# A hybrid mLSTM and attention layer on eight cores: norm sums as bf16 matmuls, gate sums over the whole array, the sigmoid one step later

## The chip, the cores and the metric

The kernel runs on the 8 NeuronCores of one Trainium2 chip. Every core runs the same program on its own data, and no core waits for another. The metric is the device time in microseconds of the slowest core. Three runs of the kernel before took 1842.62, 1843.7 and 1846.68 us, median 1843.7 us.

Each core has a matrix engine (TensorE, PE in the profile; its weight loads are listed as PEld), a vector engine (VectorE, DVE), a scalar engine (ScalarE, ACT), GpSimd (POOL) and SyncE (SP), which here only issue DMAs. Each engine works through its own queue in order, and semaphores order the engines against each other.

## The reference, cut to what matters

One layer of a streaming encoder. The prompt is 4 sequences of 8192 tokens with 1024 channels, and 8 more sequences of 32 tokens are the samples. Per token:

```python
h  = rmsnorm(x, g1) * (1 + sc1) + sh1
z  = h @ w_in                      # mLSTM q, k, v, o, i, f and attention q, k, v
log_f = log_sigmoid(f + b_f); log_i = i + b_i
# mLSTM over chunks: b = cumsum(log_f); m_t is the running maximum of b + m and b - b_s + log_i
h_m  = rmsnorm(num / max(|den|, exp(-m_t)), g_m) * sigmoid(o)
attn = banded attention, softmax with sinks
x  = x + ga1 * (concat(h_m, attn) @ w_out)
h2 = rmsnorm(x, g2) * (1 + sc2) + sh2
x  = x + ga2 * (relu(h2 @ w_up)**2 @ w_down)
```

with `rmsnorm(x, g) = x * rsqrt(mean(x*x) + eps) * g`. The states of the mLSTM (C, n and the maximum m, one value for each of 4 heads) and the last keys and values are outputs too.

## The kernel before

A sequence is split over two cores; the second core first runs over the first half's tokens, 8 tiles of 512, to bring the mLSTM state up to date (the state stage, up to about 240 us). The activations are kept with channels on the partitions: `xb`, `xr`, `hT`, `h2T` are [128 partitions, 8, tokens]. All five queues are written out by hand in one order, and nothing else schedules them.

After the state stage comes the main loop, `for k in range(NBLK + 6)` with NBLK = 32: block k = 0 is the sample (32 tokens), blocks 1 to 32 are 128 prompt tokens each. Block k runs the mixer of its own tokens, the output projection and second norm of block k-1, and the input norm of block k+2. Between these pieces, at 16 places, `ffn(k, x)` puts groups of the feed-forward of an earlier tile of 512 tokens: from k = 6 on, four blocks work through one tile, 32 groups of up projection (two blocks) and 32 of down projection (two blocks); a group is eight matmuls of 512 columns. Blocks 2 to 5 run the sample's feed-forward. In these the weights, loaded as fp32 and cast, are also written back to memory in bf16, 16 slabs of 1 MB (`load_sl`, `store_sl` on GpSimd's queue); the prompt's feed-forward reads them from there (`load_slab` on SyncE's queue).

The pieces that matter here:

- *Norm sums.* ScalarE squares the tokens (L636 and L626), VectorE sums 8 channels per partition (`r1` L963, `r2` L1209, into `rs1`, `rs2`), and TensorE sums over the partitions with an fp32 matmul against ones (`n1` L249, `n2` L255). ScalarE makes the reciprocal root from it (Ln, then Exp). n1 stands just before the attention scores `lg` in a block, n2 behind the projection `akvg`.
- *Gates.* `gates_z` adds the bias; ScalarE forms the log of the forget gate (`gates_ln`, into `lf`); TensorE sums it causally and in total (`gates_a`, L345 and L346); VectorE forms the sources (`gates_nf`, into `A12`); TensorE transposes them to 4 partitions (`gates_b`, L351); VectorE takes their maximum, the running maximum and its update on 4 partitions (`gates_m`, five instructions); TensorE spreads it to all partitions by a matmul of 4 rows with ones (`gates_c`, L355); VectorE and ScalarE form the exponentials (`gates_g`, `gates_e`). gates_c stands at the start of the next block.
- *Attention and mix.* `ex(k, 0..3)` are four exponentials of the scores on ScalarE, each multiplied by a table on VectorE (`pm`). The numerator of the mLSTM (`num`, L389 and L390) takes the PSUM banks that the first two exponentials free. `gate_sig` are the second and third of the three ScalarE steps of the output gate's sigmoid; `mix` needs the result and, through `den`, `ssq` and `fac`, the numerator. Behind `mix` VectorE does `gates_z` for the next block.
- *Second norm.* `h2` multiplies with the reciprocal root; in every fourth block (the last of a tile) eight scalings by gain and shift follow at once, in front of `gates_nf` and of the attention's normalisation `pvn`.

Nearly all instructions of VectorE and ScalarE are recorded under one line of a helper (L941, L946, L951, L956, L961, and L612 for ScalarE), so tiles tell them apart: `sb_PmA` are the exponentials, `sb_Eo` the output gate, `sb_A` the gate sources, `sb_lf` the log gates.

Of the kernel before, what the change touches and what calls it, by code (L numbers as in the profile page):

```python
# [13 lines left out]
KC = 8  # L14
# [10 lines left out]
       ("gkt", 128), ("sinks", 8), ("gmo", 4), ("stm", 1), ("stnT", 4), ("w_g", 64))  # L25
# [4 lines left out]
def build_program(NM, NP):  # L30
# [31 lines left out]
    with es:  # L62
# [38 lines left out]
        ChatS = uT[:, 28:31, :].rearrange("p a b -> p (a b)").bitcast(F32)[:, 0:516].rearrange("p (h v) -> p h v", v=129)  # L101
        knS = uT[0:TS, 31, 0:256].bitcast(F32)
# [4 lines left out]
        rs1 = sb("rs1", [128, 128], F32); rs2 = sb("rs2", [128, 128], F32)  # L107
        qT = sb("qT", [128, 4, 128], BF16); kT = sb("kT", [128, 4, 128], BF16)
# [4 lines left out]
        knf = sb("knf", [128, 128], F32); vf = sb("vf", [128, 128], F32)  # L113
# [47 lines left out]
        def mu_of(k):  # L161
            return muS if k == 0 else mu
# [36 lines left out]
        def tensor_program(e):  # L199
# [45 lines left out]

            def n1(i_, T):
                e.wait_ge(S("d_r1"), i_ + 1)
                pb = ring(("n1", i_), "a_rs1", 2 * i_ + 1)
                e.matmul(pb[:, 0:T], lhsT=ones_f[:, :], rhs=rs1[:, 0:T], start=True, stop=True).then_inc(S("p_n1"), 1)  # L249
# [91 lines left out]
            def gates_a(k):  # L341
                T = Tk(k)
                e.wait_ge(S("a_g"), 2 * k + 2)
                pb = ring(("gt", k), "d_gt", 10 * k + 10)
                e.matmul(pb[0:T, 0:4], lhsT=maskT[0:T, 0:T], rhs=lf[0:T, 0, :], start=True, stop=True)  # L345
                e.matmul(pb[0:4, 4:5], lhsT=lf[0:T, 0, :], rhs=ones_f[0:T, 0:1], start=True, stop=True).then_inc(S("p_nf"), 1)  # L346

            def gates_b(k):
                T = Tk(k)
                e.wait_ge(S("d_gt"), 10 * k + 3)  # L350
                e.transpose(out=bank(place[("gt", k)])[0:4, 128:128 + T], in_=A12[0:T, 0:4], identity=ident_f[0:T, 0:T]).then_inc(S("p_at"), 1)  # L351

            def gates_c(k):
                e.wait_ge(S("d_gt"), 10 * k + 8)
                e.matmul(bank(place[("gt", k)])[:, 256:264], lhsT=ones_f[0:4, :], rhs=RH[:, :], start=True, stop=True).then_inc(S("p_mb"), 1)  # L355
# [180 lines left out]
            gates_a(0)  # L536
            pstate(NPT - 1)
# [70 lines left out]
        def scalar_program(e):  # L608
# [12 lines left out]
            def sq1(i_, x, T):  # L621
                sq_free()
                act(sqf[:, 0:8 * T].rearrange("p (t c) -> p c t", c=KC), x, AF.Square, "a_sq1")
                last["sq"] = ("d_r1", i_ + 1)
# [7 lines left out]
            def sq2(k):  # L632
# [4 lines left out]
                last["sq"] = ("d_r2", k + 1)  # L637
# [238 lines left out]
            for k in range(NBLK + 6):  # L876
# [46 lines left out]
                if k < NBLK:  # L923
                    e.wait_ge(S("d_gt"), 10 * (k + 1) + 1)
# [14 lines left out]
        def vector_program(e):  # L939
# [22 lines left out]

            def r1(i_, T):  # L963
# [3 lines left out]
                red(rs1[:, 0:T], sqf[:, 0:8 * T].rearrange("p (t c) -> p t c", c=KC), ALU.add, "d_r1")  # L967
# [104 lines left out]
            def gates_nf(k):  # L1072
                T = Tk(k)
                e.wait_ge(S("p_nf"), k + 1)
                g = bank(place[("gt", k)])
                cp(A12[0:T, 4:8], g[0:T, 0:4], "d_gt")
                e.wait_ge(S("d_gt"), 10 * k + 2)
                tt(A12[0:T, 0:4], gz[0:T, 0, 0:4], A12[0:T, 4:8], ALU.add, "d_gt")

            def gates_m(k):  # L1080
                T = Tk(k)
                m = mu_of(k)
                e.wait_ge(S("p_at"), k + 1)
                g = bank(place[("gt", k)])
                red(bm[:, :], g[0:4, 128:128 + T], ALU.max, "d_gt")
                e.wait_ge(S("d_gt"), 10 * k + 4)
                tt(M4[:, :], bm[:, :], m[:, :], ALU.max, "d_gt")
                e.wait_ge(S("d_gt"), 10 * k + 5)
                ts(RH[:, 0:4], ident_f[0:4, 0:4], M4[:, 0:1], ALU.mult, "d_gt")
                ts(RH[:, 4:8], ident_f[0:4, 0:4], m[:, 0:1], ALU.mult, "d_gt")  # L1090
                e.wait_ge(S("d_gt"), 10 * k + 7)
                tt(m[:, :], M4[:, :], g[0:4, 4:5], ALU.subtract, "d_gt")

            def gates_g(k):
                T = Tk(k)
# [626 lines left out]
```

## Time and profile before

| | |
|---|---|
| runs, median | 1843.7 us (1842.62 to 1846.68) |
| the profiled execution | 1838.68 us |
| its span (core 5, the slowest; others from 1831.2) | 1837.1 us |
| mean granted clock of TensorE, core 5 | 0.966 |
| busy: PE, DVE, ACT, POOL | 92%, 53%, 45%, 5% |
| chain that ended last | PE 78%, DMA 7%, DVE 5%, ACT 5%, issue 3% |
| state stage and blocks 0 to 1 | to about 310 us |
| blocks 2 to 5 (sample's feed-forward) | to about 440 us |
| blocks 6 to 31 | 440 to about 1640 us |

A clock of 1.00 is 2.4 GHz, 0.50 is 1.2 GHz; a value between is a mixture over the stretch. In a timeline a row merges neighbouring instructions of one kind: start, length, engine, line, operation, tiles, shapes, count; what stands in brackets is the idle time just before it and what ended it. The length of a matmul row holds the modelled end of a pipelined instruction, so what one costs the queue is read from its start to the start of the next row. Busy shares are over the whole span and hide that the stages differ.

### The profile page before, as it was taken

What the parts mean: (1) busy time and instruction counts of PE and PEld (TensorE: products, weight loads), DVE (VectorE), ACT (ScalarE), POOL (GpSimd) and SP (SyncE); (2) the same over time, 40 slices, a digit from 0 to 9 for tenths busy, and PEclk for the clock granted to TensorE, in tenths of its full rate; (3) what the DMA queues carried; (4) which work ended last, traced back from release to release, by engine and by line L of the source; (5) the groups of instructions that cost most, each with busy time, mean ns of one, the idle gap of its engine ahead of it and who ended that gap; (6) DMA issues with size and microseconds to landing.
All of it is one profiled execution on the core that took longest, in us unless ns stands there. A gap on an engine that the chain in (4) does not pass through costs nothing.

```text
span 1837.1 us, 38422 instructions; the slowest of 8 cores (1831.2 to 1837.1 us)
## 1 busy us (share of the span) xinstructions
PE 1688.6 (92%) x13649; PEld 988.1 (54%) x13649; DVE 970.0 (53%) x2637; ACT 818.0 (45%) x1532; POOL 96.3 (5%) x180
## 2 busy tenths in 40 slices
PE   1689968788999999999999999999999999999997
PEld 0345535665555555555555555555555555555443
DVE  4267566766555465555555555555555555543210
ACT  4568534554543354345434543454345434442210
POOL 2210011110000000000000000000000000000000
PEclk9999987788999999999999999999999999999999
DMA  9899676797223522342234223422342234224543
GB/s 198 198 212 207 144 123 196 145 220 210 104 104 132 170 99 101 132 171 100 100 132 168 102 101 133 167 102 103 128 172 103 104 127 161 93 93 144 186 154 122
DMA packets 49545, 260.09 MB, mean 142 GB/s; under 512 B 5712, under 2 KB 9712, under 8 KB 25680
## 3 DMA queue, kind: packets, MB, share of 16 engines
q1 hardware_dynamic: 25872, 172.79, 27.6%
q0 software_dynamic: 23488, 84.84, 20.1%
q8 instruction: 116, 1.90, 0.4%
q14 instruction: 69, 0.57, 0.1%
HBM read 260.99 MB, written 34.48 MB: 161 GB/s over the span
## 4 chain that ended last, share of the span: by engine, by line
PE 78%; DMA 7%; DVE 5%; ACT 5%; issue 3%; POOL 1%; DVEq 0%; ACTq 0%; POOLq 0%; SPq 0%
PE psp L461 22%; PE psp L483 22%; PE psp L235 13%; PE psp L445 6%; PE psp L317 6%; DMA sb_h2T<-w_ada 2%; DMA wdn_s<-sb_fs 2%; ACT sb_uT L612 2%; DMA wdn_s<-sb_uT 1%; ACT sb_Eo L612 1%; DMA sb_fs<-wup_s 1%; PE psp L435 1%; PE psp L413 1%; DMA sb_xr<-xp 1%; PE psp L425 1%
## 5 line engine op out<-in xcount | busy, mean ns | idle before, releaser
L461 PE MATMUL psp<-sb_h2T,sb_fs 128*128 128x512 bf16 x2048 | 472.9, 379 | 0.9 <-DMA sb_fs<-wup_s 0.9
L483 PE MATMUL psp<-sb_uT,sb_fs 128*128 128x512 bf16 x2048 | 471.4, 379 | 0.0
L483 PEld LDWEIGHTS psp<-sb_uT,sb_fs 128*128 128x128 bf16 x2048 | 193.4, 98 | 205.2 <-issue 2.7
L461 PEld LDWEIGHTS psp<-sb_h2T,sb_fs 128*128 128x128 bf16 x2048 | 192.9, 98 | 205.2 <-issue 4.6
L612 ACT ACTIVATE sb_uT<-psp 128x512 bf16<-128x512 f32 x288 | 172.3, 598 | 240.4 <-PE psp L461 224.2
L951 DVE SCALAR_TENSOR_TENSOR sb_xr<-psp,sb_modT,sb_xr 128x128 f32<-128x128 f32 (+1 forms) x320 | 120.0, 426 | 278.9 <-PE psp L445 154.2
L235 PE MATMUL psp<-sb_win,sb_hT 128*128 128x512 bf16 (+3 forms) x1056 | 235.5, 369 | 7.9 <-ACT sb_PmA L612 7.4
L941 DVE TENSOR_TENSOR sb_uT<-sb_uT 128x512 bf16<-128x512 bf16 x256 | 108.3, 423 | 205.4 <-ACT sb_uT L612 203.8
L235 PEld LDWEIGHTS psp<-sb_win,sb_hT 128*128 128x128 bf16 (+1 forms) x1056 | 105.1, 101 | 115.1 <-issue 21.3
L612 ACT ACTIVATE sb_sq<-sb_xr 128x1024 f32<-128x1024 f32 x48 | 99.0, 2063 | 120.9 <-DVE sb_rs L961 92.8
L445 PEld LDWEIGHTS psp<-sb_PmA,sb_wout 128*128 128x128 bf16 x2112 | 121.2, 98 | 13.2
L317 PE MATMUL psp<-sb_hT,sb_win 128*128 128x128 bf16 (+1 forms) x2112 | 126.9, 218 | 0.7 <-DVE sb_G L941 0.5
L445 PE MATMUL psp<-sb_PmA,sb_wout 128*128 128x128 bf16 (+1 forms) x2112 | 126.7, 218 | 0.0
L235 PE MATMUL psp<-sb_win,sb_uT 128*128 128x512 bf16 (+1 forms) x520 | 125.6, 397 | 0.0
L317 PEld LDWEIGHTS psp<-sb_hT,sb_win 128*128 128x128 bf16 x2112 | 120.1, 98 | 8.4 <-issue 2.0
L612 ACT ACTIVATE sb_Eo<-psp 128x512 f32<-128x512 f32 (+1 forms) x66 | 39.6, 600 | 168.8 <-PE psp L235 168.8
L1533 POOL DMA_DIRECT2D ym<-sb_xr x64 | 34.7, 542 | 1312.1 <-DVE sb_xr L951 1299.8
L612 ACT ACTIVATE sb_PmA<-psp,sb_rks 128x512 bf16<-128x512 f32 (+1 forms) x130 | 86.5, 678 | 18.0 <-PE psp L413 17.9
L961 DVE TENSOR_REDUCE sb_rs<-sb_sq 128x128 f32<-128x1024 f32 (+1 forms) x66 | 78.4, 1188 | 22.7 <-ACT sb_sq L612 22.7
L235 PEld LDWEIGHTS psp<-sb_win,sb_uT 128*128 128x128 bf16 x520 | 51.6, 102 | 60.2 <-issue 10.9
L612 ACT ACTIVATE sb_kT<-psp 128x512 bf16<-128x512 f32 (+1 forms) x33 | 19.4, 588 | 116.7 <-PE psp L317 116.7
L612 ACT ACTIVATE sb_sq<-sb_xb 128x1024 f32<-128x1024 f32 x32 | 66.0, 2064 | 0.0
(214 smaller groups left out, 1755.6 us busy)
## 6 DMA issues: line engine op xcount, KB each, us to landing
sb_fs<-wup_s SPq DMA_DIRECT2D x64, 1024.0 KB, 4.9
sb_fs<-wdn_s SPq DMA_DIRECT2D x64, 1024.0 KB, 5.3
sb_xr<-xp SPq DMA_DIRECT2D x8, 2048.0 KB, 14.5
sb_xb<-xmb SPq DMA_DIRECT2D x32, 512.0 KB, 6.7
ym<-sb_xr POOLq DMA_DIRECT2D x64, 256.0 KB, 4.5
sb_xr<-xm POOLq DMA_DIRECT2D x12, 1024.0 KB, 7.8
sb_fs<-w_ada POOLq DMA_DIRECT2D x24, 256.0 KB, 20.3
sb_h2T<-w_ada POOLq DMA_DIRECT2D x24, 256.0 KB, 20.7
```

Source lines behind the costliest of these rows:

```text
L235: i = e.matmul(pb[0:T, 0:ncols], lhsT=src[:, kc, :], rhs=win[:, kc, c0:c0 + ncols], start=(kc == 0), stop=(kc == KC - 1))
L317: i = e.matmul(pb[:, h * 128:h * 128 + T], lhsT=win[:, kc, c0 + h * 128:c0 + (h + 1) * 128], rhs=hTk(k)[:, kc, :], start=(kc == 0), stop=( ...
L413: i = e.matmul(o, lhsT=kTs[ks][r0:r0 + 64, kv, 0:Tb], rhs=qTs[r0:r0 + 64, 2 * kv:2 * kv + 2, 0:T], start=True, stop=True)
L425: i = e.matmul(pa[0:T, g * 65:(g + 1) * 65], lhsT=Pm[2 * kv + ti][0:Tb, g * 128:g * 128 + T], rhs=vsw[ks][0:Tb, kv, :], start=(ti == 0), s ...
L445: i = e.matmul(pb[:, cc * 128:cc * 128 + T], lhsT=wout[:, kc, c * 128:(c + 1) * 128], rhs=mixT[:, kc, 0:T], start=(kc == 0), stop=(kc == K ...
L461: i = e.matmul(pb, lhsT=fs[q % 2][:, kc, (s % 4) * 128:(s % 4 + 1) * 128], rhs=h2T[u % 2][:, kc, :], start=(kc == 0), stop=(kc == KC - 1))
L483: i = e.matmul(pb, lhsT=w[:, j, :], rhs=uT[:, j, :], start=(j == 0), stop=(j == 31))
L612: i = e.activation(out=out, in_=in_, func=func, **kw)
L941: i = e.tensor_tensor(out=out, in0=a, in1=b, op=op)
L951: i = e.scalar_tensor_tensor(out=out, in0=a, scalar=s, in1=b, op0=op0, op1=op1)
L961: e.tensor_reduce(out=out, in_=a, axis=AX.X, op=op).then_inc(S(sem), 1)
L1533: e.dma_start(out=ym_d[u, c], in_=xr[u % 2][:, c, :]).then_inc(S("st_ya" if c < 4 else "st_yb"), 16)
```

## The change

- `n1` and `n2` become three accumulating bf16 matmuls against bf16 ones. VectorE splits the fp32 sum into three bf16 parts (`split`: cast, subtract, cast, subtract). The parts lie in `Pm[3]` and `mixB`. The tile of squares is released after the sum, ahead of the split.
- The total of the log forget gate is formed on all 128 partitions (lhsT = ones [T, 128]). The sources lie in a tile `GA` [128, 128], all of which is transposed; the maximum over tokens goes to `BM` [128, 1], and a second transpose, with BM's column repeated 128 times, puts the four maxima on every partition. The running maximum lives replicated in `GA[:, 8:12]`; VectorE's steps on 4 partitions go. For block 0, `mu_rep` replicates the state stage's value once.
- `gate_sig` moves behind `ex(k, 1)`.
- The scalings of `h2` become `h2g`, behind `gates_nf` and `pvn`.
- Small tiles move into other tiles' unused columns; the cached values load into `uT`'s.

```diff
 def n2(k):
-    e.matmul(pb[:, 0:T], lhsT=ones_f[:, :], rhs=rs2[:, 0:T], start=True, stop=True).then_inc(S("p_n2"), 1)
+    for s in range(3):
+        i = e.matmul(pb[:, 0:T], lhsT=ones_b[:, :], rhs=rb2[:, s, 0:T], start=(s == 0), stop=(s == 2))
+    i.then_inc(S("p_n2"), 1)
...
 def gates_a(k):
     e.matmul(pb[0:T, 0:4], lhsT=maskT[0:T, 0:T], rhs=lf[0:T, 0, :], start=True, stop=True)
-    e.matmul(pb[0:4, 4:5], lhsT=lf[0:T, 0, :], rhs=ones_f[0:T, 0:1], start=True, stop=True).then_inc(S("p_nf"), 1)
+    e.matmul(pb[:, 4:8], lhsT=ones_f[0:T, :], rhs=lf[0:T, 0, :], start=True, stop=True).then_inc(S("p_nf"), 1)
 def gates_b(k):
-    e.transpose(out=bank(place[("gt", k)])[0:4, 128:128 + T], in_=A12[0:T, 0:4], identity=ident_f[0:T, 0:T])
+    e.transpose(out=bank(place[("gt", k)])[:, 128:128 + T], in_=GA[0:T, :], identity=ident_f[0:T, 0:T])
 def gates_c(k):
-    e.matmul(bank(place[("gt", k)])[:, 256:264], lhsT=ones_f[0:4, :], rhs=RH[:, :], start=True, stop=True)
+    e.transpose(out=bank(place[("gt", k)])[:, 256:384], in_=BM[:, 0:1].to_broadcast([128, 128]), identity=ident_f[:, :])
...
+def mu_rep():
+    e.wait_ge(S("d_gtp"), 11 * (NPT - 1) + 8)
+    e.wait_ge(S("d_bm"), 1)
+    e.transpose(out=ring(("mur",), "d_flag", 2)[:, 0:128], in_=BM[:, 0:1].to_broadcast([128, 128]), identity=ident_f[:, :]).then_inc(S("p_mur"), 1)
...
+def split(dst, src, sem, done):
+    n = nsp[sem]
+    nsp[sem] = n + 3
+    cp(dst[0], src, sem)
+    e.wait_ge(S(sem), n + 1)
+    tt(src, src, dst[0], ALU.subtract, sem)
+    e.wait_ge(S(sem), n + 2)
+    cp(dst[1], src, sem)
+    e.wait_ge(S(sem), n + 3)
+    tt(dst[2], src, dst[1], ALU.subtract, done)
...
 def r2(k):
-    red(rs2[:, 0:T], sqf[:, 0:8 * T].rearrange("p (t c) -> p t c", c=KC), ALU.add, "d_r2")
+    red(rs2[:, 0:T], sqf[:, 0:8 * T].rearrange("p (t c) -> p t c", c=KC), ALU.add, "d_q2")
+    e.wait_ge(S("d_q2"), k + 1)
+    split([rb2[:, s, 0:T] for s in range(3)], rs2[:, 0:T], "d_s2", "d_r2")
...
 def gates_m(k):
-    red(bm[:, :], g[0:4, 128:128 + T], ALU.max, "d_gt")
-    tt(M4[:, :], bm[:, :], m[:, :], ALU.max, "d_gt")
-    ts(RH[:, 0:4], ident_f[0:4, 0:4], M4[:, 0:1], ALU.mult, "d_gt")
-    ts(RH[:, 4:8], ident_f[0:4, 0:4], m[:, 0:1], ALU.mult, "d_gt")
-    tt(m[:, :], M4[:, :], g[0:4, 4:5], ALU.subtract, "d_gt")
+    red(BM[0:4, :], bank(place[("gt", k)])[0:4, 128:128 + T], ALU.max, "d_gt")
 def gates_g(k):
-    cp(A12[:, 8:12], g[:, 260:264], "d_gt")
-    tt(G[:, 0:12]..., A12[:, 0:12]..., g[:, 256:260]..., ALU.subtract, "d_gt")
+    tt(MR[:, :], g[:, 256:260], GA[:, 8:12], ALU.max, "d_gt")
+    tt(G[:, 0:12]..., GA[:, 0:12]..., MR[:, :]..., ALU.subtract, "d_gt")
+    tt(mu_to(k), MR[:, :], g[:, 4:8], ALU.subtract, "d_gt")
...
 # ScalarE, main loop
-    gate_sig(k)
     ex(k, 1)
+    gate_sig(k)
...
 # VectorE, main loop
     gates_nf(k + 1)
     pvn(k)
+    h2g(k - 1)
```

## Rows read from the trace of the kernel before

**Rows 1.** Stretches: window, length, busy us (instructions) by engine, granted clock, DMA share, GB/s.
```profile
440.00:1650.00 1210.00, 1190.69 (x9399) 699.46 (x9400) 663.67 (x1853) 548.48 (x1085) 33.02 (x61) 1.00 0.35 123
...
310.00:320.00 10.00, 10.00 (x139) 8.86 (x138) 3.75 (x12) 4.64 (x9) 0.00 (x0) 0.83 0.01 2
320.00:330.00 10.00, 6.87 (x81) 4.13 (x78) 6.87 (x12) 6.87 (x10) 0.05 (x1) 1.00 0.00 0
```

**Rows 2.** TensorE's waits from 440 to 1650 us: total us, times, longest.
```profile
PE psp L389 <- ACT sb_PmA L612: 11.3, 14, 0.8
PE psp L351 <- DVE sb_A L941: 6.4, 6, 1.3
```

**Rows 3.** The chain that ended last, in order of time: start, us.
```profile
396.85 31.05 DMA wdn_s<-sb_fs
427.96 12.07 DMA sb_fs<-wup_s
```

**Rows 4.** TensorE's timeline: an up block, the next up block, a down block.
```profile
1027.14 0.38 PE L255 MATMUL psp<-sb_rs,sb_ones_f 128*128 128x128 f32 x2
1027.36 1.89 PE L461 MATMUL psp<-sb_h2T,sb_fs 128*128 128x512 bf16 x8
1029.09 0.35 PE L345 MATMUL psp<-sb_lf,sb_cst 128*128 128x4 f32 x2
1029.37 0.19 PE L346 MATMUL psp<-sb_ones_f,sb_lf 128*4 128x1 f32 x2
1029.49 0.66 PE L425 MATMUL psp<-sb_vsw,sb_PmA 128*128 128x65 bf16 x16
...
1033.56 0.27 PE L351 MATMUL psp<-sb_cst,sb_A 128*4 128x128 f32 x1
1033.66 3.62 PE L461 MATMUL psp<-sb_h2T,sb_fs 128*128 128x512 bf16 x16
1037.12 1.89 PE L235 MATMUL psp<-sb_win,sb_hT 128*128 128x512 bf16 x8
1038.94 0.38 PE L355 MATMUL psp<-sb_RH,sb_ones_f 4*128 4x8 f32 x2
1039.25 0.40 PE L435 MATMUL psp<-sb_ident_b,sb_qn 128*128 128x128 bf16 x4
...
1075.50 0.35 PE L345 MATMUL psp<-sb_lf,sb_cst 128*128 128x4 f32 x2
...
1171.93 0.27 PE L351 MATMUL psp<-sb_cst,sb_A 128*4 128x128 f32 x1 [1.35 <-DVE sb_A L941]
```

**Rows 5.** VectorE's timeline in the first of these up blocks and the down block.
```profile
1022.19 0.43 DVE L941 TENSOR_TENSOR sb_PmA<-sb_PmA,sb_tblB 128x512 bf16<-128x512 bf16 x1 [1.40 <-ACT sb_PmA L612]
...
1023.47 0.42 DVE L941 TENSOR_TENSOR sb_PmA<-sb_PmA,sb_tblA 128x512 bf16<-128x512 bf16 x1
1023.81 0.15 DVE L956 COPY sb_st<-psp 128x4 f32<-128x4 f32 x1
1024.07 0.16 DVE L951 SCALAR_TENSOR_TENSOR sb_st<-sb_st 128x4 f32<-128x4 f32 x1
...
1168.11 2.67 DVE L946 TENSOR_SCALAR sb_h2T<-sb_h2T,sb_gam,sb_modT 128x512 bf16<-128x512 bf16 x8
```

**Rows 6.** ScalarE's timeline in both up blocks.
```profile
1020.16 1.35 ACT L612 ACTIVATE sb_Eo<-sb_Eo 128x512 f32<-128x512 f32 x2
1021.42 0.67 ACT L612 ACTIVATE sb_PmA<-psp,sb_rks 128x512 bf16<-128x512 f32 x1
...
1022.47 0.69 ACT L612 ACTIVATE sb_PmA<-psp,sb_rks 128x512 bf16<-128x512 f32 x1
...
1075.04 0.21 ACT L612 ACTIVATE sb_lf<-sb_lf 128x4 f32<-128x4 f32 x1
```

**Rows 7.** VectorE's groups by form: busy us, mean ns.
```profile
L956 DVE CAST sb_ident_b<-sb_cst 128x128 bf16<-128x128 f32 x1 | 0.2, 227 | 4.5 <-DMA sb_cst<-cst 4.5
L941 DVE TENSOR_TENSOR sb_knf<-sb_knf,sb_cst 128x128 f32<-128x128 f32 x1 | 0.3, 292 | 0.1
```

More of the change, by code:

```diff
@@ L248, in n1 @@
                 pb = ring(("n1", i_), "a_rs1", 2 * i_ + 1)
-                e.matmul(pb[:, 0:T], lhsT=ones_f[:, :], rhs=rs1[:, 0:T], start=True, stop=True).then_inc(S("p_n1"), 1)
+                for s in range(3):
+                    i = e.matmul(pb[:, 0:T], lhsT=ones_b[:, :], rhs=rb1[:, s, 0:T], start=(s == 0), stop=(s == 2))
+                i.then_inc(S("p_n1"), 1)
             def n2(k):
@@ L254, in n2 @@
                 pb = ring(("n2", k), "a_rs2", 2 * k + 1)
-                e.matmul(pb[:, 0:T], lhsT=ones_f[:, :], rhs=rs2[:, 0:T], start=True, stop=True).then_inc(S("p_n2"), 1)
+                for s in range(3):
+                    i = e.matmul(pb[:, 0:T], lhsT=ones_b[:, :], rhs=rb2[:, s, 0:T], start=(s == 0), stop=(s == 2))
+                i.then_inc(S("p_n2"), 1)
             def n1p(t):
@@ L343, in gates_a @@
                 e.wait_ge(S("a_g"), 2 * k + 2)
-                pb = ring(("gt", k), "d_gt", 10 * k + 10)
+                pb = ring(("gt", k), "d_gt", 7 * k + 7)
                 e.matmul(pb[0:T, 0:4], lhsT=maskT[0:T, 0:T], rhs=lf[0:T, 0, :], start=True, stop=True)
-                e.matmul(pb[0:4, 4:5], lhsT=lf[0:T, 0, :], rhs=ones_f[0:T, 0:1], start=True, stop=True).then_inc(S("p_nf"), 1)
+                e.matmul(pb[:, 4:8], lhsT=ones_f[0:T, :], rhs=lf[0:T, 0, :], start=True, stop=True).then_inc(S("p_nf"), 1)
             def gates_b(k):
                 T = Tk(k)
-                e.wait_ge(S("d_gt"), 10 * k + 3)
-                e.transpose(out=bank(place[("gt", k)])[0:4, 128:128 + T], in_=A12[0:T, 0:4], identity=ident_f[0:T, 0:T]).then_inc(S("p_at"), 1)
+                e.wait_ge(S("d_gt"), 7 * k + 3)
+                e.transpose(out=bank(place[("gt", k)])[:, 128:128 + T], in_=GA[0:T, :], identity=ident_f[0:T, 0:T]).then_inc(S("p_at"), 1)
             def gates_c(k):
-                e.wait_ge(S("d_gt"), 10 * k + 8)
-                e.matmul(bank(place[("gt", k)])[:, 256:264], lhsT=ones_f[0:4, :], rhs=RH[:, :], start=True, stop=True).then_inc(S("p_mb"), 1)
+                e.wait_ge(S("d_gt"), 7 * k + 4)
+                e.transpose(out=bank(place[("gt", k)])[:, 256:384], in_=BM[:, 0:1].to_broadcast([128, 128]), identity=ident_f[:, :]).then_inc(S("p_mb"), 1)
+            def mu_rep():
+                e.wait_ge(S("d_gtp"), 11 * (NPT - 1) + 8)
+                e.wait_ge(S("d_bm"), 1)
+                e.transpose(out=ring(("mur",), "d_flag", 2)[:, 0:128], in_=BM[:, 0:1].to_broadcast([128, 128]), identity=ident_f[:, :]).then_inc(S("p_mur"), 1)
             def scores(k):
@@ L623, in sq1 @@
                 act(sqf[:, 0:8 * T].rearrange("p (t c) -> p c t", c=KC), x, AF.Square, "a_sq1")
-                last["sq"] = ("d_r1", i_ + 1)
+                last["sq"] = ("d_q1", i_ + 1)
             def rstd1(i_, T):
@@ L636, in sq2 @@
                 act(sqf[:, 0:8 * T].rearrange("p (t c) -> p c t", c=KC), x2v(k), AF.Square, "a_sq2")
-                last["sq"] = ("d_r2", k + 1)
+                last["sq"] = ("d_q2", k + 1)
             def rstd2(k):
@@ L966, in r1 @@
                     e.wait_ge(S("d_h1"), i_)
-                red(rs1[:, 0:T], sqf[:, 0:8 * T].rearrange("p (t c) -> p t c", c=KC), ALU.add, "d_r1")
+                red(rs1[:, 0:T], sqf[:, 0:8 * T].rearrange("p (t c) -> p t c", c=KC), ALU.add, "d_q1")
+                e.wait_ge(S("d_q1"), i_ + 1)
+                split([rb1[:, s, 0:T] for s in range(3)], rs1[:, 0:T], "d_s1", "d_r1")
             def h1(i_, x, dst, T):
@@ L1220, in h2 @@
                     tt(h2s[:, :, :], x2v(0), rs2[:, 0:T].unsqueeze(1).to_broadcast([128, KC, T]), ALU.mult, "d_h2")
-                    e.wait_ge(S("d_h2"), 1)
-                    e.wait_ge(S("d_gam"), 2)
-                    for c in range(KC):
-                        ts(h2s[:, c, :], h2s[:, c, :], gam[:, 1, 1, c:c + 1], ALU.mult, "d_h2s" if c == KC - 1 else None, s2=modT[:, 24 + c, 1:2], op1=ALU.add)
                     return
@@ L1232, in h2, with h2g @@
                 tt(h2T[tl % 2][:, :, b * 128:(b + 1) * 128], x2v(k), rs2[:, :].unsqueeze(1).to_broadcast([128, KC, 128]), ALU.mult, "d_h2")
-                if b == 3:
+            def h2g(k):
+                tl, b = divmod(k - 1, 4)
+                if k == 0:
+                    e.wait_ge(S("d_h2"), 1)
+                    e.wait_ge(S("d_gam"), 2)
+                    for c in range(KC):
+                        ts(h2s[:, c, :], h2s[:, c, :], gam[:, 1, 1, c:c + 1], ALU.mult, "d_h2s" if c == KC - 1 else None, s2=modT[:, 24 + c, 1:2], op1=ALU.add)
+                elif b == 3:
                     e.wait_ge(S("d_h2"), k + 1)
@@ L1368, in vector_program @@
             gates_g(0)
+            e.wait_ge(S("p_mur"), 1)
+            ts(GA[:, 8:12], bank(place[("mur",)])[:, 0:4], flag[:, 0:1], ALU.mult, "d_flag")
             kr(0, TS, 3)
@@ L1444, in vector_program @@
                         e.memset(vsw[0][:, :, 64:65], 1.0)
+                if end:
+                    h2g(k - 1)
                 ffn(k, 13)
```

82 lines of the change are left out of this document (44 added, 38 removed).

## The prediction

> **What bounds the kernel now.** I read the stretches first, then TensorE's waits, then the timelines of three blocks. From 440 to 1650 us TensorE is busy 1190.69 of 1210.00 us at granted clock 1.00 [rows 1]: this stage, blocks k = 6 to 31, is a packed TensorE queue, and whatever leaves that queue leaves the time. Its idle time is nearly all two waits: 14 times the numerator matmul (L389) for ScalarE's exponentials, 11.3 us, and 6 times the gate transpose (L351) for VectorE, 6.4 us [rows 2]. Of the 26 blocks 14 run the up projection beside the mixer (k = 6, 7, 10, 11, ... 31) and 12 the down projection; the 14 waits are one in each up block, the 6 are in every second down block. Before 440 us DMA decides: a 31.05 us store of rewritten FFN weights from 396.85 and a 12.07 us reload from 427.96 end at 440.03 on the chain of waits [rows 3].
>
> **The change, part by part, in the stage from 440 to 1650 us.**
>
> *Running maximum (gates_c).* The 4-row matmul L355 starts at 1038.94, though the 8 matmuls of 512 columns before it (0.216 each, as the eight from 1027.36 to 1029.09 show) began at 1037.12 and end at 1038.85, and its successor starts at 1039.25 [rows 4]: 0.09 gap and 0.31, 0.40 in all. The new full-array transpose streams 128 fp32 columns in one pass, as L351 does in 0.10 (1033.56 to 1033.66). I take 0.11: -0.29, 26 times, -7.5 us. Upper end: if the weight load shows, 0.11 more. The new operand is read with stride 0, which no row shows; the same ends.
>
> The Trainium skill (TensorEngine Tiling (Array Packing), Key Properties) says that a change of tiling mode drains TensorE. L355's 0.09 agrees; L351, in a 4-column tile, starts where its predecessor ends and costs one pass, so there the trace does not. The sum goes by the rows.
>
> *Norm sums.* The fp32 sum L255 takes 0.22 (1027.14 to 1027.36) [rows 4]; three bf16 matmuls of 128 columns are three times 0.056 (a fourth of the 0.216 of a 512-column one), 0.17: -0.05 for each of the two norms, -0.10 a block. In the 12 down blocks this is -1.2 us; in the up blocks it precedes a wait that ends later anyway (below), so 0 there.
>
> *Gate sums (gates_a).* The second sum L346 loads 4 columns and takes 0.12 (1029.37 to 1029.49). The new one has L345's shape, two fp32 passes of 4 columns with 128 columns of weights; L345 took 0.28 here [rows 4], and an fp32 pair of 128-column passes 0.22. I take 0.21: +0.09, 26 times, +2.3 us; ends 0 and +0.16 (+4.2).
>
> The Trainium skill (TensorE: Matmul & The Clock Gate, LDWEIGHTS) has the load cost go by columns, 128/1.2 = 107 ns against 3 for 4 columns: against this change in the second sum and in both transposes. By it alone two unhidden loads would cost 26 times 0.21, 5.6 us more. L255, with the same 128 fp32 weight columns in each pass, takes no longer than its two streams: the load lies under the matmuls before it.
>
> *Gate transpose (gates_b).* One fp32 pass before and after: 0; upper end one more pass, 0.11, or +2.8 us.
>
> *h2's scaling behind the gates.* In every second down block VectorE does eight scalings, 2.67 us from 1168.11, ahead of the gate sums; L351 then waits 1.35 in that block [rows 4, 5]. Moved behind pvn, they release the transpose 2.67 us earlier, more than the wait, so all 6.4 us go [rows 2]. Their own reader, the next tile's first up matmul, stands in the next block, and pvn's reader behind the block's last groups. The wait is half of what is taken away, so I keep one value: -6.4.
>
> *Sigmoid behind the second exponential.* ScalarE does the pair Eo (1.35) at 1020.16, then the second exponential at 1021.42 to 1022.09, then the third at 1022.47 [rows 6]. L389 waits for the second; 1.26 earlier it no longer waits (0.81, 14 times). But the next thing is late: the gate sum L345 waits for the logarithm of the gates. In the next up block that ended at 1075.25 and L345 started at 1075.50 [rows 4, 6], at its limit already; at 1029.09 the queue reached it just in time. What comes between is VectorE's chain (third table product, denominator, mix, gate bias). The third product starts at 1023.47 because the second (1022.19), the state update and a square stand before it [rows 5]; with these done early it starts at the third exponential's end, 1022.47 + 0.69 + 0.10 = 1023.26. So the chain gains 0.21, and where the queue had not waited at L345 a little more. I take 0.3 of the 0.81: 14 times, -4.2 us. L345 should now wait about 0.6 in each up block. Ends: 0 and -11.3.
>
> *Splitting the sums on VectorE.* Each sum gains four dependent steps. Casting 128x128 fp32 to bf16 took 227 ns and an fp32 product of that size 292 [rows 7]; a dependent step starts 0.10 after the end of the one before (1023.81 to 1024.07 for 0.15) [rows 5]. So 2(0.23 + 0.10) + 2(0.29 + 0.10) = 1.44 us, twice a block. Queued behind them are the squares, the query scaling, the masked scores (first split) and the first table product and h1 (second). All end before a ScalarE product that they meet: VectorE sits idle 1.40 us just before the second table product [rows 5], and in TensorE's order three groups of eight 512-column matmuls (1.73 each) stand between the scores and the first reader of the scaled query, with the norm sum just before it. Cost 0; without this cover up to the part of 1.44 that exceeds 1.40 on the gate chain, plus any unforeseen lengthening: I allow +0.3 in each up block, +4.2. The maximum's five VectorE steps become one and the final ones two to three: off the path.
>
> **Before 440 us.** In blocks 0 and 1 the sums are on the path: three splits of 1.44 are 4.3 us against two sigmoid pairs of 1.35 [rows 6], the scaling of h2 and a shorter gate step. I take 0, plus or minus 4. The extra memsets, the replicated maximum (one transpose) and the cache load into another tile move no more bytes and stand beside the first weight loads or in this 4. From 330 us on, DMA fixes the first FFN matmul [rows 3], so a wait saved there gives nothing. After 1650 us nothing changes.
>
> **Sum.** -7.5 - 1.2 + 2.3 - 6.4 - 4.2 = -17.0 us. The profiled execution took 1838.68 us, hence 1821.7. It lies 5.0 us under the median of the runs shown, 1843.7; what is timed is compared with that: 1843.7 - 17.0 = 1826.7 us.
>
> **Rivals.** (1) *The gate wait takes nearly all, or fp32 loads show*: the sigmoid's 4.2 is 0 and gates_a costs 4.2: gain 10.9, with the gate transpose's 2.8 too 8.1; about 1834. For: L345 is at its limit. Against: the third product does start earlier. (2) *The gate chain moves up with the numerator*: all 11.3 is gained, 24 us, 1820. For: denominator and mix need the numerator. Against: the third exponential, whose place on ScalarE is unchanged, stands before them. (3) *Each small tile drains the array*: leaving the 4-column tiles saves two switches of 0.09 for each of L346 and L351, 26 times, 9.4 us: 1817. L351's missing gap speaks against it. The Trainium skill (TensorEngine Tiling (Array Packing), Key Properties) states it for every change of mode. (4) *Slower: the clock.* The first FFN matmul comes a fixed DMA chain after block 2, which runs at 310 to 330 us at clock 0.83 and 1.00 [rows 1]. If the longer waits for the split sums before it leave the clock at its lower level, 1.2 GHz, those 20 us take 10(0.83/0.5 - 1) + 10 = 16.6 us more; with rival 1's 8.1 that is +8.5: 1852. It decides from a loss over 8 us there, a granted clock under about 0.65. Against: the clock rises there now after waits of the same kind. (5) *The pieces eat each other*: the gate chain comes 0.3 later (+4.2 instead of -4.2, so 8.6 gained), fp32 loads show (4.7 less), the early stage takes 4: nothing left, 1844.
>
> **How the numbers follow.** Forecast 0.42, rival 1 0.23, 2 0.16, 3 0.05, 4 0.07, 5 0.07. Faster by over 0.2% (3.7 us, about what a measurement of this kernel can tell from no change) are the forecast and rivals 1 to 3: 0.86; within it 0.07; slower 0.07. The range leaves out rival 4 and the far parts of 3 and 5: 1813 to 1840 us, the early stage's 4 us included. The forecast's own range is 1820 to 1832.
>
> **What would show it.** Right: the maximum's transpose at 0.11 without a gap; L389's and L351's waits gone in the full-speed stage; a new wait of about 0.6 us at L345 in up blocks; the second gate sum at 0.21; first FFN matmul at 440 us, give or take 4. Wrong: waits of TensorE for the split sums after 440 us, no wait at L345 (rival 2) or one over 0.9 (rivals 1, 5), or a lower clock in 310 to 330 us.

## The result, and the profile after

The changed kernel takes 1829.3 us (median of 4 runs, 1828.31 to 1831.78), 0.991 of the kernel before (95% interval 0.9892 to 0.9929): 16.6 us less by the ratio, where 17.0 were forecast for a time of 1826.7 us. The sum came out; several of its terms did not, and their errors nearly cancel, so that the total is this near is partly luck. The profiled execution took 1828.84 us, its slowest core 1827.3.

The stretches first (window, length, busy us and instructions of TensorE, its weight loads, VectorE, ScalarE, GpSimd, then granted clock, DMA share, GB/s):

```profile
310.00:320.00 10.00, 9.56 (x112) 7.02 (x113) 6.60 (x27) 4.14 (x10) 0.00 (x0) 0.80 0.14 44
320.00:330.00 10.00, 8.39 (x96) 5.68 (x93) 6.38 (x18) 5.59 (x6) 0.00 (x0) 1.00 0.00 0
...
440.00:450.00 10.00, 3.67 (x15) 1.79 (x16) 1.80 (x6) 1.24 (x2) 0.00 (x0) 0.51 0.93 307
440.00:1650.00 1210.00, 1196.42 (x9524) 704.34 (x9525) 706.22 (x1998) 549.37 (x1089) 33.57 (x62) 1.00 0.39 126
```

Against [rows 1] the clock of 310 to 330 us is as it was. What is new is 440 to 450 us: TensorE is busy 3.67 of 10 us, at about half the clock. TensorE's waits from 440 to 1650 us (engine, line, what it waited for: total us, times, longest) show what stands there:

```profile
PE psp L477 <- DMA sb_fs<-wup_s: 6.1, 1, 6.1
PE psp L242 <- ACT sb_PmA L629: 3.9, 14, 0.5
PE psp L366 <- DVE sb_BM L978: 2.0, 1, 2.0
PE psp L356 <- issue: 1.1, 5, 0.3
PE psp L356 <- ACT sb_lf L629: 1.0, 2, 0.5
PE psp L242 <- DVE sb_xb L973: 0.4, 1, 0.4
```

The two waits of [rows 2] are gone. In their place are 14 short ones at L242, the keys-and-gates matmul, one in each up block; a few at the gate sum L356; and 6.1 us, once, at the first FFN matmul L477. The chain of waits (start, us) shows what that one waited for:

```profile
370.98 35.61 DMA wdn_s<-sb_uT
...
408.16 27.84 DMA wdn_s<-sb_fs
436.06 11.37 DMA sb_fs<-wup_s
```

Against [rows 3] the second store starts 11 us later, and the reload ends at 447.43 instead of 440.03. TensorE's timeline of an up block answers to [rows 4]:

```profile
1024.44 1.06 PE L242 MATMUL psp<-sb_win,sb_hT 128*128 128x264 bf16 x8 [0.26 <-ACT sb_PmA L629]
1025.34 0.33 PE L265 MATMUL psp<-sb_mixB,sb_ones_b 128*128 128x128 bf16 x3
1025.51 1.89 PE L477 MATMUL psp<-sb_h2T,sb_fs 128*128 128x512 bf16 x8
1027.51 0.35 PE L356 MATMUL psp<-sb_lf,sb_cst 128*128 128x4 f32 x2
1027.73 0.36 PE L357 MATMUL psp<-sb_lf,sb_ones_f 128*128 128x4 f32 x2
1027.95 0.65 PE L441 MATMUL psp<-sb_vsw,sb_PmA 128*128 128x65 bf16 x16
...
1035.56 1.89 PE L242 MATMUL psp<-sb_win,sb_hT 128*128 128x512 bf16 x8
1037.29 0.27 PE L366 MATMUL psp<-sb_cst,sb_BM 128*128 128x128 f32 x1
1037.40 0.39 PE L451 MATMUL psp<-sb_ident_b,sb_qn 128*128 128x128 bf16 x4
```

Read it by starts. The norm sum L265 now takes 0.17 (1025.34 to 1025.51), the second gate sum L357 0.22, and the maximum's transpose L366 0.11, with no gap: the eight matmuls before it take their 1.73. The FFN group from 1025.51 also takes 1.73 and ends its turn at 1027.24, but L356 starts at 1027.51: 0.27 of waiting that the waits view does not list. (Starts here mean: what an instruction or a group costs is read from its start to the next start, and what exceeds its usual turn is a gap.) The waits at L242 are longer by starts too: 0.43 in 13 of 14 up blocks on core 5, where the view has 0.28.

### The profile page after: what moved, and what is told of

The parts are those of the page before. It is cut to its first block, busy times and chain, and to the rows that moved or that the text cites. A ratio compares the mean times of both kernels' runs of the same rounds, so it can differ in the third digit from the quotient of the medians.

```text
span 1827.3 us, 38861 instructions; the slowest of 8 cores (1817.5 to 1827.3 us)
## 1 busy us (share of the span) xinstructions
PE 1675.5 (92%) x13683; PEld 982.3 (54%) x13683; DVE 1016.2 (56%) x2805; ACT 814.8 (45%) x1532; POOL 96.8 (5%) x180
## 4 chain that ended last, share of the span: by engine, by line
PE 77%; DMA 9%; ACT 5%; DVE 4%; issue 4%; POOL 1%; DVEq 0%; ACTq 0%; POOLq 0%; SPq 0%
PE psp L499 24%; PE psp L477 20%; PE psp L242 14%; PE psp L461 6%; PE psp L328 6%; DMA sb_h2T<-w_ada 2%; DMA wdn_s<-sb_uT 2%; ACT sb_uT L629 2%; DMA wdn_s<-sb_fs 2%; ACT sb_PmA L629 1%; DMA sb_fs<-wup_s 1%; PE psp L441 1%; DMA sb_xr<-xp 1%; PE psp L429 1%; DMA sb_fs<-wdn_s 1%
## 5 line engine op out<-in xcount | busy, mean ns | idle before, releaser
L477 PE MATMUL psp<-sb_h2T,sb_fs 128*128 128x512 bf16 x2048 | 474.5, 380 | 7.6 <-DMA sb_fs<-wup_s 7.6
L477 PEld LDWEIGHTS psp<-sb_h2T,sb_fs 128*128 128x128 bf16 x2048 | 192.4, 98 | 212.2 <-issue 13.6
L242 PE MATMUL psp<-sb_win,sb_hT 128*128 128x512 bf16 (+3 forms) x1056 | 231.2, 364 | 19.1 <-ACT sb_PmA L629 18.5
L242 PEld LDWEIGHTS psp<-sb_win,sb_hT 128*128 128x128 bf16 (+1 forms) x1056 | 103.1, 100 | 127.2 <-issue 35.2
L242 PE MATMUL psp<-sb_win,sb_uT 128*128 128x512 bf16 (+1 forms) x520 | 126.8, 399 | 0.0
L242 PEld LDWEIGHTS psp<-sb_win,sb_uT 128*128 128x128 bf16 x520 | 51.6, 103 | 61.1 <-issue 12.6
```

What stands on the lines that cost most here:

```text
L242: i = e.matmul(pb[0:T, 0:ncols], lhsT=src[:, kc, :], rhs=win[:, kc, c0:c0 + ncols], start=(kc == 0), stop=(kc == KC - 1))
L477: i = e.matmul(pb, lhsT=fs[q % 2][:, kc, (s % 4) * 128:(s % 4 + 1) * 128], rhs=h2T[u % 2][:, kc, :], start=(kc == 0), stop=(kc == KC - 1))
```

## Where the time went

From the starts of all eight cores I take two stretches for each kernel: the *lead*, from the last 128x8 gate matmul of the state stage (at about 220 us) to the first FFN matmul, and the *main stage*, from there to the last token matmul (`tokmm`). The rest, to the last TensorE instruction, has medians of 164 to 165.5 us. Medians over the cores:

| kernel | ratio to before (95%) | median us | lead | main stage |
|---|---|---|---|---|
| before | | 1843.7 | 219.1 | 1218.1 |
| changed | 0.9910 (0.9892 to 0.9929) | 1829.3 | 224.8 | 1200.1 |
| sig_alone | 0.9973 (0.9962 to 0.9984) | 1838.45 | 220.9 | 1216.3 |
| h2g_alone | 0.9959 (0.9945 to 0.9973) | 1837.15 | 219.2 | 1212.8 |
| gates_alone | 0.9959 (0.9943 to 0.9975) | 1835.87 | 219.7 | 1212.5 |
| no_split | 0.9901 (0.9879 to 0.9922) | 1826.48 | 216.7 | 1202.4 |
| late_split | 0.9878 (0.9855 to 0.9902) | 1819.35 | 216.3 | 1199.9 |
| sig_undone | 0.9934 (0.9917 to 0.9951) | 1829.05 | 225.3 | 1202.5 |
| fourth_exp_first | 1.0054 (1.0036 to 1.0072) | 1852.15 | 222.8 | 1222.6 |
| late_split_bias | 0.9845 (0.9819 to 0.9871) | 1814.06 | 218.1 | 1192.3 |
| three_edits | 0.9831 (0.9814 to 0.9848) | 1809.57 | 215.5 | 1192.1 |
| four_edits | 0.9836 (0.9806 to 0.9867) | 1811.81 | 215.3 | 1192.9 |

So in these executions the change gained 18.0 us in the main stage and lost 5.7 ahead of it, 12.3 together, where all runs give 16.6 by the ratio and 14.4 by the medians: the profiled execution of the kernel before was itself 5.0 us under its median. The main stage agrees within 1.3 us between the cores of these two executions. The lead does not, and a difference of two us in it need not be the edit's: `sig_alone` has 1.8 more than the kernel before, although its TensorE comes 1.5 us earlier to block 5 (counted as below). The loss differs by core: the lead was 217.9 to 220.3 before and is 222.1 to 227.1 after. The main stage holds 1.7 us of it: eight matmuls that took 1.89 us at its start before take 3.57 on most cores after. Without them it gained 19.7. The main stage of the other kernels holds this slow start on some cores and not on others.

## The experiments

**Each part by itself.** First the sigmoid's move, in the kernel before:

```diff
 ex... in ScalarE's order
-gate_sig(k)
 ex(k, 1)
+gate_sig(k)
 ffn(k, 9)
```

> The kernel before with one edit: the sigmoid's two steps stand behind the second exponential. Theory A (the prediction's step): the numerator's wait (0.81 us, 14 times, 11.3 in all) goes, and the gate sum (L345) waits about 0.5 us longer in each up block instead; gain 4.2 us, about 1839.5. Theory B (from the trace of the changed kernel): what is late next is the fourth exponential, which frees the bank of the keys-and-gates matmul (L235, 264 columns): about 0.28 us there, 14 times, and some 2 us at the gate sum; gain about 5.3 us, 1838.4. The two differ little in time and clearly in the waits between 440 and 1650 us. Rival C: the gate chain moves up with the numerator and nothing is late: gain 11.3 us, 1832.4.

Gain 5.0 us by the ratio (2.9 to 7.0). Rival C falls. The waits from 440 to 1650 us, here of core 2, tell A from B:

```profile
PE psp L351 <- DVE sb_A L941: 6.4, 6, 1.3
PE psp L461 <- DMA sb_fs<-wup_s: 6.0, 1, 6.0
PE psp L235 <- ACT sb_PmA L612: 4.1, 14, 0.5
PE psp L345 <- ACT sb_lf L612: 0.6, 2, 0.3
```

The numerator's wait is gone, and L235 for the fourth exponential stands in its place: theory B. What releases L235 is not a value but a bank: the logits that the fourth exponential reads lie in it. By starts (core 5) the numerator's gaps were 13.6 us, more than the 11.3 of the view; 6.5 are back at L235 and some 3.3 at the gate sum, so 3.8 are gained in the main stage. The slow start of the stage, told at the end, takes 1.7 of this back on five of the eight cores.

h2's scalings in the kernel before: `h2` leaves out its last loop, and a new `h2g(k - 1)` runs it behind `pvn(k)`.

> The kernel before with one edit: h2's eight scalings stand behind the gate sums and the window's normalisation. Theory: the gate transpose's wait (L351, 6.4 us in six blocks) goes whole, gain 6.4 us, about 1837.3. Rival: the scalings now delay the first up matmul of the next tile or the maximum's step, so that a wait of the same kind stands there: no gain, 1843.7.

Gain 7.6 us by the ratio (5.0 to 10.1), which holds the 6.4. The waits of L351 are gone and no other came behind the first FFN matmul; the theory stands. (By starts the six gaps ahead of L351 were 1.17 to 1.51, together 7.4 us, and all are gone.) Ahead of the first FFN matmul the slowest core waits 6.2 us for the weights.

The gate sums and transposes over the whole array, as the changed kernel with all other parts undone (the edit in short):

```diff
-n1, n2: three bf16 matmuls of ones_b with the split sum
+n1, n2: one fp32 matmul of ones_f with rs1 or rs2, no split
-ex(k, 1); gate_sig(k)
+gate_sig(k); ex(k, 1)
-h2g(k - 1) behind pvn(k)
+h2g(k - 1) behind h2(k - 1)
```

> The changed kernel with the norm sums in fp32 again and the sigmoid and h2's scalings in their old places: what is left is the gate sums and transposes over the whole array and the maximum on all partitions. Theory (the account of the queue's slots in the changed kernel's trace): maximum's step 8.2 to 2.8 us and the gap ahead of it 2.4 gone, gate sums 9.2 to 10.5: gain 6.5 us, about 1837.2. Rival 1 (prediction's terms): -7.5 and +2.3, 5.2 us, 1838.5. Rival 2 (it is this part that costs in the early blocks, 0 to 2, where the gate chain is on the path): the first FFN matmul comes later than 440 us and the gain is 3 or less, over 1840.

Gain 7.6 us by the ratio (4.6 to 10.5). The lead stays within 0.6 us, so rival 2 falls; theory and rival 1 are too near to each other for the time, and the account below decides for the theory. The three parts together make 20.2 us by the ratios, where the changed kernel with all four gains 16.6. The intervals are too wide to show from this that the fourth part, the splits, costs; the next run tests it.

**The splits.** The first two lines of the last diff alone, in the changed kernel:

> The changed kernel with both norm sums as one fp32 matmul again, without the splits on VectorE. Theory (the splits are what makes the early blocks late): the first FFN matmul comes some 4 us earlier, at about 440 us on the median core and without a wait of over 2 us for its weights, while from 440 to 1650 us the two sums cost 2.7 us more; in all 1 to 3 us faster than the changed kernel, about 1827. Rival (the late first FFN matmul is not from the splits, but from the DMA of that execution or another part of the change): it stays at 442 to 448 us, and the time is 2.7 us longer, about 1832.

The lead falls by 8.1 us, the main stage grows by 2.3. The theory stands, but not its saying that no wait over 2 us would be left: TensorE waits 4.5 us for the first FFN weights (median; 8.0 on the slowest core), hardly more than the 4.1 (median) of the changed kernel: the DMA chain came earlier nearly as much as TensorE did, and the wait between them stayed. The time is only 1.7 us less by the ratio, within the intervals. TensorE's waits from 225 to 440 us show the place; first the kernel before, then the changed one:

```profile
PE psp L235 <- ACT sb_PmA L612: 7.4, 6, 1.7
PE psp L389 <- ACT sb_PmA L612: 7.3, 6, 1.8
...
PE psp L413 <- ACT sb_Eo L612: 5.8, 4, 1.5
...
PE psp L249 <- DVE sb_rs L961: 2.1, 2, 1.3
```

```profile
PE psp L242 <- ACT sb_PmA L629: 14.6, 6, 2.9
PE psp L257 <- DVE sb_PmA L958: 12.1, 7, 2.9
PE psp L356 <- ACT sb_lf L629: 10.5, 7, 3.4
```

The norm sum (L249, now L257) waits 12.1 instead of 2.1 us for VectorE, and takes the place of L413's 5.8 behind it. The numerator's 7.3 us are gone too, and the keys-and-gates matmul waits 14.6 instead of 7.4; what the sigmoid's move is worth here is told by `sig_undone` below. If this is right, the splits should be left out where TensorE waits for them, and kept where its queue is full (the edit in short):

```diff
 def n1(i_, T):
+    if i_ < 8: wait for d_q1; one fp32 matmul of ones_f with rs1; return
 def n2(k):
+    if k < 5: wait for d_q2; one fp32 matmul of ones_f with rs2; return
 (r1 and r2 return ahead of split() in the same blocks)
```

> The changed kernel with the norm sums in fp32 and unsplit while TensorE still waits for them (first sum up to block 7, second up to block 4), split and in bf16 from there. Theory (the splits cost on the path of blocks 0 to 5 and pay only in the packed stage): first FFN matmul as in the kernel without splits, 217 us after the last adaLN-gate matmul instead of 225 (medians over the cores), and from there to the last token matmul 1200 us as in the changed kernel instead of 1202.4: about 6 to 8 us less than the changed kernel, 1822. Rival (the first FFN matmul is set by DMA, which the splits only happened to meet late): the wait for its weights grows by what is saved, 1827 or more.

(Its "last adaLN-gate matmul" is a wrong name for the state stage's last gate matmul, from which the lead is counted.) Lead 216.3, main stage 1199.9: both as the theory has them, and the time is 10 us lower (1819.35; by the ratios 5.9 us, the intervals just overlap). The rival's wait did not grow on the median core (4.1 to 3.7 us), but on the slowest the first FFN matmul still waits 8.3 us for its weights.

**The sigmoid in the changed kernel.** The diff of `sig_alone` the other way round:

> The changed kernel with the sigmoid's two steps ahead of the second exponential again. Theory (trace of the changed kernel: of the numerator's 11.3 us some 5.8 came back as waits for the fourth exponential and for the logarithm of the gates): the numerator waits 11 us again, the new waits go, 5.5 us longer than the changed kernel and about 1 more in blocks 0 to 5: 1835.5. Rival 1 (the prediction's 4.2): 1833.5. Rival 2 (the sigmoid alone gained 5.0 only because something else was not yet moved, and is worth the whole 11.3 beside the other parts): 1840.

The waits did what the theory says:

```profile
PE psp L405 <- ACT sb_PmA L629: 11.2, 14, 0.8
...
PE psp L356 <- issue: 0.3, 1, 0.3
```

But the main stage is only 2.4 us longer, not 5.5. Theory and both rivals had the size too large. By starts on core 5, the new waits are 0.43 (L242) and about 0.3 more than without the move (L356) in each up block, against 0.96 at the numerator: 0.2 is left, 14 times. By the ratios it is 4.4 us, with overlapping intervals; I go by the starts. The lead is 0.5 us longer, although TensorE itself comes 3.4 us later in block 5 (below).

**What is late after the sigmoid.** The wait at L242 names the fourth exponential. It was put earlier:

```diff
 ex(k, 2)
-ssq(k)
 ffn(k, 10)
 ex(k, 3)
+ssq(k)
 fac(k)
```

> The changed kernel with ScalarE's fourth exponential ahead of the numerator's squares. Theory: the wait at the keys-and-gates matmul (L242 for sb_PmA, 4.0 us in 14 up blocks) is for the bank that this exponential frees, and goes; 4 us less, about 1825. Rival 1: the squares come 0.6 us later, and with them the denominator, the mix and the gate bias on VectorE: the gate sum (L356) waits 0.3 to 0.6 us more in each up block, 1829 to 1834. Rival 2 (the fourth exponential waits for its logits, not for its place): nothing moves.

Rival 1, but dearer than it said: slower than the kernel before. L242's wait is gone, and in its place stands

```profile
PE psp L356 <- ACT sb_lf L629: 22.4, 14, 1.9
```

VectorE's timeline in one up block says why:

```profile
1028.69 0.69 DVE L978 TENSOR_REDUCE sb_cst<-sb_sq 128x4 f32<-128x512 f32 x1 [1.01 <-ACT sb_sq L629]
...
1029.94 0.42 DVE L958 TENSOR_TENSOR sb_PmA<-sb_PmA,sb_tblB 128x512 bf16<-128x512 bf16 x1
1030.44 1.12 DVE L968 SCALAR_TENSOR_TENSOR sb_qn<-psp,sb_cst,sb_Eo 128x128 bf16<-128x128 f32 x4
1031.81 0.16 DVE L958 TENSOR_TENSOR sb_gz<-psp,sb_cst 128x8 f32<-128x8 f32 x1
```

VectorE stands 1.01 us for the numerator's squares. Behind it in the queue is everything up to the gate bias `sb_gz`, for which the logarithm and then L356 wait. The bias needs nothing of this: its matmul L242 began at 1028.40 and its successor at 1029.30. It is only queued behind the mix (`sb_qn`).

That is not all of the 22.5 us by which the main stage is longer. By starts on core 5 the gaps ahead of the gate sum grow from 5.1 to 24.5 us and L242's 6.3 go, which makes 13.1. Another 8.5 are the clock: in six places on this core, six or seven on every core, the granted clock falls to 0.50, the lower level of 1.2 GHz, shortly after the longer wait, and a group of eight takes some 3.2 us instead of 1.73. One of them (TensorE's timeline, then the stretches from 656 us with the clock behind the instruction counts):

```profile
660.28 1.89 PE L477 MATMUL psp<-sb_h2T,sb_fs 128*128 128x512 bf16 x8
663.85 0.36 PE L356 MATMUL psp<-sb_lf,sb_cst 128*128 128x4 f32 x2 [1.67 <-ACT sb_lf L629]
...
664.88 3.45 PE L477 MATMUL psp<-sb_h2T,sb_fs 128*128 128x512 bf16 x8
```

```profile
656.00:664.00 8.00, 6.33 (x37) 3.26 (x35) 5.71 (x22) 4.62 (x15) 0.00 (x0) 1.00 0.31 112
665.00:668.00 3.00, 3.00 (x10) 1.08 (x8) 2.54 (x9) 0.11 (x1) 0.00 (x0) 0.50 0.45 186
```

In no other profiled execution here does the clock fall between 455 and 1640 us, on any core.

So the bias was moved ahead of the mix, alone and with the fourth exponential, on top of late splits:

```diff
 pm(k, 3)
+gates_z(k + 1)    # from k = 1 on; before, behind ffn(k, 11)
 mix(k)
```

> The changed kernel with late splits and with the gate bias ahead of the mix on VectorE; the fourth exponential stays behind the numerator's squares. With it the four combinations of these two moves are there. Theory (the gate sum L356 waits because the bias stands behind the mix, the keys-and-gates matmul L242 because of the fourth exponential, each by itself): L242's 4.0 us stay, what TensorE waits ahead of the gate sum shrinks from some 0.3 us a block to 0; 3 to 4 us less than with late splits alone, about 1816. Rival (the bias is late because the matmul that it reads is late, 0.43 us a block): nothing is gained by this move alone, 1819.4; only the two moves together gain.

> The changed kernel with late splits, the fourth exponential ahead of the numerator's squares, and the gate bias ahead of the mix on VectorE. Theory: the late splits' 6 to 8 us, the 4.0 us at the keys-and-gates matmul and the 2.1 us at the gate sum (L356) all go: about 1817. Rival: VectorE reaches the gate bias before the keys-and-gates matmul has ended and stands there, so that the mix and what follows it comes late and a wait appears at another matmul (the window's sums, the transposes of the mix): 1822 or more.

The bias alone: main stage 1192.3, and by starts on core 5 the gap ahead of the gate sum is 0.00 in all 14 up blocks (0.27 to 0.54 with late splits alone), while L242 keeps its 4.0. The rival falls. Both moves: main stage 1192.1, the time 1809.57 us. Of the waits between 440 and 1650 us this is left:

```profile
PE psp L366 <- issue: 0.9, 5, 0.2
PE psp L242 <- DVE sb_xb L983: 0.4, 1, 0.4
PE psp L366 <- ACT sb_lf L639: 0.3, 1, 0.3
```

(L366 is the gate sum in this kernel.) L242's wait is gone. The two moves do not add up: by starts some 0.27 came back ahead of the gate sum, 3.8 us in all, for the 6.3 that went at L242. The two medians hide what is left of this, as four cores of the bias alone had no slow start of the stage; in the times the intervals overlap. The forecast of 1817 was 7 us too long. The exponential's new place, which made the main stage 22.5 us longer by itself, costs nothing of the kind once the bias no longer hangs on what stands behind it.

A last move put the gates' logarithm on ScalarE ahead of the eviction that stood before it:

> The three edits, and the gates' logarithm on ScalarE ahead of the squared-relu eviction that stood before it. Theory: of the 0.28 us that TensorE still idles ahead of the gate sum in each of 14 up blocks some 0.15 goes, 2 us less: about 1807.5. Rival: ScalarE stands at the logarithm for the gate bias and evicts the up group later, whose bank TensorE then waits for: 1810 or more.

By starts on core 5 the gaps ahead of the gate sum halve (3.8 to 1.8 us), but the main stage is 1192.9: nothing gained. `three_edits` has the lowest time, 1.7% under the kernel before (0.9831); its interval overlaps those of `late_split_bias` and `four_edits`.

## Why the prediction was right, and where it was wrong

The account of the main stage is made on the same core 5 in both kernels (1219.1 to 1199.4 us): start-to-start times summed by operation, and gaps by starts.

| term | predicted | measured |
|---|---|---|
| maximum's step | -7.5 | -7.8: 8.2 to 2.8, and 2.4 of gaps ahead of it gone |
| norm sums | -1.2 | -2.7: 13.6 to 10.9 |
| gate sums | +2.3 | +0.9: second 3.2 to 5.8, first 6.0 to 4.7, window's sums behind 13.1 to 12.7 |
| gate transpose | 0 | 0: 2.8 to 2.8 |
| h2's scalings | -6.4 | -7.4 (6.4 in the waits view) |
| sigmoid | -4.2 | -2.4 (sig_undone), -3.1 in this account: 13.6 gone, 6.3 and 4.2 come |
| splits after 440 us | 0 | 0: no wait for them; late_split against no_split shows the sums' 2.5 gained |
| before 440 us | 0, plus or minus 4 | +5.7 (median lead) and +1.7 of clock behind it |

The terms of this stage, 1.1 us of smaller gains (a wait of 0.8 ahead of L413 that is gone, 0.3 behind the maximum's step) and 1.5 us lost to the slow start on this core make the -19.7 measured.

*Right.* The maximum, the gate transpose and the cover over the splits after 440 us, each with the duration forecast, and the scalings, whose wait went whole as forecast; the view from which it was sized lists 1.0 us too little. The clock of 310 to 330 us did not fall (rival 4), and the early loss did not eat the gain (rival 5).

*Norm sums, mis-sized.* The step let the 14 up blocks gain nothing, since a wait behind would end later anyway. Both sums are 0.05 shorter in all 26 blocks, and the wait behind did not grow by it: by starts L242 waits 6.6 us without the splits and 6.3 with late splits, the gate sum 4.6 and 4.7. The exponential for which L242 waits reads scores that stand behind the first sum, so its end moves with that sum; the step took it as fixed. (Its 0.056 for a matmul of 128 columns is not a fourth of 0.216, which is 0.054; the trace has 0.056.)

*Gate sums, mis-sized the good way.* The second sum costs +0.10 each, as forecast (+0.09). That the 4-column shape also held up its neighbours was not in the sum: the last pass of the first sum takes 0.11 instead of 0.18 now, 1.8 us in 26, of which its first pass gives 0.5 back in the blocks where TensorE now waits ahead of it. This fits rival 3's mechanism, at a part of its price; L351's shape, also 4 columns wide, gave nothing. The Trainium skill (TensorEngine Tiling (Array Packing), Key Properties) has a change of mode drain TensorE: the trace agrees for the 4-row step (2.4 us in 26) and for the second gate sum (1.8), not for the transpose.

The Trainium skill (TensorE: Matmul & The Clock Gate, LDWEIGHTS) has a weight load take the number of its columns divided by 1.2 in ns, for 128 columns an estimate of 107 ns. The second gate sum takes 5.8 us in 52 passes, 0.11 each with 4 columns to stream: the trace agrees there. In the full-array transposes, 0.11 for a pass of 128 columns, nothing of a load beside the stream shows.

*Sigmoid, the step that failed in its place.* It named one successor, the gate sum at 0.6 us in each up block. There are two, and the nearer one was not foreseen: the fourth exponential frees the bank of L242, 0.43 by starts, and the gate sum takes about 0.3 more (0.27 to 0.63 in all, where some 0.6 was forecast). The prediction looked for who waits for a value, and not for who waits for a bank. Two errors cancel in part here: the gap at the numerator was 0.97 and not 0.81. Net 2.4 of 4.2.

*Before 440 us, the step that failed.* It set three splits of 4.3 us against two sigmoid pairs, h2's scaling and a shorter gate step, and forecast the first FFN matmul at 440 us, give or take 4. It came at 447.67 on the profiled core, and at 439.2 to 447.9 over the cores (435.0 to 441.4 before). TensorE's own part can be followed by the starts of the keys-and-gates matmul, counted like the lead, as medians over the cores: in block 1 at 79.9 before, 84.7 changed, 79.2 without splits; in block 5 at 204.4, 207.6 and 199.9. So the splits cost 5.5 us up to block 1, more than the 4.3 of the three that were counted, and 2.2 more to block 5; and what was to pay for them, 4.5 us of the other parts, came for the most part in blocks 2 to 5, where the splits cost too. Part of the 5.5 may be the clock: from 280 to 290 us core 5 has 0.87 before, 0.69 changed and 0.86 without splits. The sigmoid's move did pay: without it (`sig_undone`) block 1 comes at 88.1 and block 5 at 211.0, and alone it brings block 5 from 204.4 to 202.9. In all TensorE is 3.2 us later, within the bound.

The rest is DMA, and there the sentence failed that a wait saved ahead of DMA gives nothing: it was not asked what a wait added costs. The stores are paced by TensorE: GpSimd's queue waits, slab by slab, for the sample's FFN groups. On core 5 the first store starts at 370.88 instead of 368.13, and the chain from it to the end of the reload lasts 75.9 instead of 71.9 us. Before, TensorE had come 0.56 us ahead of its weights on that core: the two were level, and whatever is later now shows at once. The chain's own length moves as much as this: it is 72.3 to 77.2 us on the cores of the changed kernel and 70.1 to 74.3 on the seven of `sig_undone` that show it, whose first stores start up to 4 us later; so its lead is only 0.5 us longer. Why the chain is longer in one execution than in another, and why the lead differs by up to 5 us between the cores of one execution in the changed kernel and by 8.6 with late splits, stays open: single 1 MB stores took 27 to 36 us, and no run here took that apart.

## What to carry to other kernels

Price a moved or added step in every stage by itself: the splits pay 2.5 us where TensorE's queue is full and cost some 8 of the lead where it waits, and a condition on the block number takes the one without the other. When a wait goes, look for the next one among banks to be freed as well as values to be read, then walk the queue of the engine behind it: here a small step was late only because a large one stood ahead of it, and the same move of an exponential made the main stage 22 us longer before that was mended, 13 by waits and most of the rest by the clock, and cost nothing of the kind after.

## What the runs showed that was not expected

The waits view lists less than the starts show: on core 5 of the changed kernel 4.0 against 6.3 us at L242, and 2.0 against 5.1 at L356. Small idle times are best read from starts and the known turn of a group (1.73 us for eight).

The first eight FFN matmuls take 3.57 us instead of 1.89 on most cores of the changed kernel. On the profiled core they take 3.28, at a granted clock of 0.51 from 440 to 450 us, near the lower level of 1.2 GHz, after TensorE had waited 2.0 and 6.1 us for a maximum and for the weights. With late splits it is the same:

```profile
440.70 3.57 PE L487 MATMUL psp<-sb_h2T,sb_fs 128*128 128x512 bf16 x8 [8.28 <-DMA sb_fs<-wup_s]
```

On these cores the wait for DMA goes with 1.7 us more than it lasts. It does not go by that wait alone: in `gates_alone` the three cores that waited 1.3 to 1.9 us started at full speed and the five that waited 4.1 or more did not, but in `fourth_exp_first` three cores that did not wait for the weights at all took 3.37 to 3.41.
